# Streaming encoder block on eight cores: chains 4 to 7 in one batch, 12 to 15 in two pairs, instruction orders redrawn

### What is the reference?

```python
h = rmsnorm(x, norm_g)
q, k, v, z_a, u_b, v_b, z_b, g_a, g_b = split(h @ w_in)      # 1024 -> 5632
# stick-breaking attention, 8 heads of 64, per query t over keys s < t:
z = (q * 64**-0.5) @ k.T
log_keep  = where(s < t, log_sigmoid(-z), 0)
log_stick = reverse_cumsum(log_keep) - log_keep
w   = where(s < t, exp(log_sigmoid(z) + log_stick), 0)
y_a = (w @ v) * silu(z_a)
# chunked spatial gating, 8 groups of 64, chunks of 128 positions:
y_b = gelu(u_b) * (w_spatial_masked @ layernorm(gelu(v_b)) + b_spatial) * silu(z_b)
merged = sigmoid(g_a) * (y_a @ w_up_a) + sigmoid(g_b) * (y_b @ w_up_b)
out = rmsnorm(x + merged @ w_out, final_norm_g)
```

### Which lines change?

`batches` is grouped otherwise. Before, the batches had 16 units each from chain 4 to 15, apart from the pairs 8 and 9, 10 and 11 with 24. Now chains 4 to 7, 12 and 13, 14 and 15 make three batches of 32 units; 22 batches are left of 25. The number of steps `z` and `c` stays, but their order in `ENT` follows from the batches: `kl` puts min(8, half a batch, slots left) score units of the next batch ahead of the carries. After a batch of 32 that is 4, after one of 16 it is 8. The four order strings are all drawn anew, in their full length; the first runs of the one of TensorE stand here.

```diff
 PE_ORDER = unpacked(
-    "15fafaf2afafa3fa2f2af2a3f2a3f2a11fa23f2afa5fa2f2a5fafa3fa2fafa2faoa2fafaf2afao2a2f2a2f2a2fafafaoa5f2"
+    "15fa3fafafaf2a2fa3fa2faf3a2fa12fafafa18f2a5fa5f2a3fa2f2a6fafa2fa3fa2f2a2f2afo2a3f2a3fao2afafaoafafa2"
...
-    batches = [[0, 1, 2, 3], [4, 5], [6, 7], [8, 9], [10, 11]] + [[c] for c in range(12, NCH)]
+    batches = [[0, 1, 2, 3], [4, 5, 6, 7], [8, 9], [10, 11], [12, 13], [14, 15]] + [[c] for c in range(16, NCH)]
     NBA = len(batches)
```

More of the change, by code:

```diff
@@ L33 @@
 PE_ORDER = unpacked(
-    "15fafaf2afafa3fa2f2af2a3f2a3f2a11fa23f2afa5fa2f2a5fafa3fa2fafa2faoa2fafaf2afao2a2f2a2f2a2fafafaoa5f2"
[L35 to L47, removed]
-ACT_ORDER = unpacked(
[L49 to L58, removed]
@@ L59 @@
-DVE_ORDER = unpacked(
[L60 to L73, removed]
@@ L74 @@
-SP_ORDER = unpacked(
[L75 to L78, removed]
+    "15fa3fafafaf2a2fa3fa2faf3a2fa12fafafa18f2a5fa5f2a3fa2f2a6fafa2fa3fa2f2a2f2afo2a3f2a3fao2afafaoafafa2"
@@ new lines @@
+    "f2a2f2afaf2afao2a2f2a7f2a5foa2fafo4f2a3fa2fa2f2af2o2a2fa3f2a4f2a2f2a4f2a2f2a2o2a5f2a2fa2f2a2o2a4f2a2"
+    "f2a7f2a4fa2fa3f2a4f2a2o2a2f2aoa6f2a2fa2f2a3f2a2o2a2f2a4f2a2f2ao12fa8fa5fa2fa6f2a3o2a3f2a3fa2f2a3f2a2"
+    "f2a2f2a2o2a5f2a4f2a4f2a2fao2a2f2a9f2a4fao2fa4fo2a2f2a2f2a2o2a2fo2a4f2a2f2a2f2afo2a3f2a4f2a3f2a2fo2a4"
+    "f2a3fa3foa2f2a4f2a3fafafafa3ofo2fa3f2a2faf2afafaoaf2ao2afa2fafao2a2f2a6f2a10f2a4fo2a4f2a2f2a4f2a2fo2"
+    "a3f2afo2a2f2afo2a2f2a7fafa2f2a2ofa2f2a3fa6f2a4fo2ao8f2a4f2afa2f2aoaf2a2o2f3a2faoafafof2afa2f2a2f2a3f"
@@ new lines @@
+    "2aof2a6f2a2f2a2fa2o4fafa5f2a2fa2fa3fa2f2a3o2a2f2a2f2a2faf2a3f2a2f2aof2afo2a6fafa13f2ao6f2a4f2a2f2afo"
+    "2a2fafaoa2f2aof2aoafao2a3f2a2fa8fa7fa3f2a6f2a2oa2fa3f2a2f2a2fo2a2f2afo2a2f2a3f2a2fo2a2f2ao5fafa2f2a3"
+    "f2a11f2o2a5fa3f2a4f2a2f2a2o2afafafafafao2afo2a4f2a3f2aof2a2f2a3f2a2o2a3f2a3fa2f2afoa2f2a2f2a2o2a2f2a"
+    "3f2a2f2a7f2af2afo3faoa2f2a2fao2a2f2aof2a4f2aof2a3f2a15fa2o2a2f2a2f2a3f2a5f3afafof2aoafafo2aoaf2a3f2a"
+    "2f2a7f2ao3f2a2o2a4f2a2f2a4f2a2fa6fa2fa3foa2f2aof2a6f2a2o2a3f2a2f2aof2a2f2a2f2a18fao2a2f2a2fo2a2f2a4f"
@@ new lines @@
+    "2a2fafo2f2ao2ao3afaoao2afa4f2a3f2a2o2a5fa2f2a4f2a3f2a6f2a12fafaf2ao3f2aof2a3f2afo2a3f2a2oa3f2a2f2a3f"
+    "a13f2a2o2a3f2a3f2a3f2aoaf3a5f3ao2fafaoaf2a7f2a2o2a3f2a4f2a2f2a2o2a5f2a2f2a2o2a3f2a2f2a3fa2f2a2fa4f2a"
+    "2f2ao3f2a4f2a2o4f2a3f2a3f2ao2f2a17fo2a4f2a2f2aoa2f2a2f2ao2fo2fa2f2a7f2a3fo3f2o8f5o33f")
+ACT_ORDER = unpacked(
+    "4r2erereareae5ar2e4a2eaea3eraerea2er2e2a2earea2erae2ae3ae2ae3ae6ar2aearae3a2e3ae2ar2a2e6ae2a2e4ae2ae"
+    "r2aerae8ae2ae2aeara2e2are2a2e2a2e5ae2ae2ae2ar2ae2ar4ae2ae2aereae3aer2a2e3a2e2arae2ae2ae6ae2ar2aerea2"
+    "eaeaer3eae3aeaer2arae2ae4ae6aere2a2e2a2e2ar2e3ae4aeae2aeae8ae4aeaea2e2ae2ae3ae3ae2ae2aeaeae2agergere"
+    "2g2ae5ae3ae2ae4g2ea2re3ae2ae3a2e4ae7aeae2aeae2a2e4a2e4a2e3ae3ae8ar2ar5ar2areae2g2e2g2aere2agege2ge2r"
+    "e2areae2a2e10aeae7aeae3a2e5aeae3a2e2ae2aeae4ae7ar4ar4ar4ara2eage2g2er2gr2ere3geaear2a2e2ae2ae2aeae12"
+    "aeaea2e2a2ea2e3ae2ae3aeae9ar4ar4ar3aeareaeage2geg2r2ege3graere2aea2eae2ae5ae12ae2ae2ae4ae2ae2ae3ae5a"
+    "e3aeae3aeae6ar9a2r5aeare2ae2gegeregre2ger2gare4a2e2a2e2ae4a2e13aeaea2e5a2e4a2e3aeae3a2e5ar3ar10ara2e"
+    "a2g2eger2gr2erge2gear2aeraeae2ae2ae4a2e14aeae2aeae4a2e2a2e4a2ea2e7ar6ar3ar2aearaeagerg3e3gegrg2a2e2a"
+    "2raea2e2ae3ae3ag4a2e4aeae6a2e3ae4ae2ae3ae3ae2aeae2ae8ar3ar2ar2aearaea2geg3er3g2eg2rg2eare2ae2ae2ae3a"
+    "eae2aeaeae4a9e4r")
@@ new lines @@
+DVE_ORDER = unpacked(
+    "6re4r3e3r2e3reper4p4er2ep2epe2r2erereprprpep2eprperpe5r3ep3exeperexerprpyxr2pr2pyepx3pr3pey3pe2pepep"
+    "r2e2pyex2erxperexrxeyexexpr2p2rpeyrperepepepxpexpyep5e2rperpe4pe2pr3pyxerxrxpepxeprp2eprpere2pyex2ex"
+    "e3per2e2rper3pre2pexrp2ep2epryexeprx2ep2erxepype2pexpr3prprpxpe2pe2prpepe2prperep2eyp2exexpexpex2ep2"
+    "xye2pepx3p2ep2e5p2epexp3r4prpy2pr2p2r2px2r4x2ep4rx5rp3rery3rerx2r3erpe3rpe3pe4per3pe4pepepxr2prepexy"
+    "e2pre2p2xpr2e2p2epxprpereprpx2erpeperpreprxep2epx4pxyrpxrprxp3rp2rpre2rpe2rp9rp2rep3rerprpryprprxexe"
+    "2r2e2rp2e4px2prp2erxexper4pey4per2epxpepxeprpxe3prerp2erpx2ereprpex2repe4prepypep2r2pxrx2rp3r2x2rper"
+    "p3re5rxp4rerp2re5rx3perer2e2reyepr4pepe4peperpxpepepxre2pxexprp2e2pxrpre3p3erprxpe2per3pereyrpere3pe"
+    "re2xprprxp2r2p3rx4rx2rep3re2rp3rp2rperpre5r2prxp2ere2rper4p2e2pyxpxexpex2rpxepe2pe2per4pr2px2pe4pe2p"
+    "rpepepy4p2er2e2rxpexepxrprx2epxp2e2r2perpep2rpxp2rx3rp3r2pr3pypep3rp2rpreprp6re2re5r2xe2x2ere3r3p2ep"
+    "2xepex3pr2e3pr4pr4pepepyrp2epre4pexererexperpexepxr2ep2rpxrepx2epeprx4p2rp5rpr2p3rp2rer2p2rp2rer2p3r"
+    "pre4re3ryr4xexr2ere2r2pepe2xpere6p2e2pry6peprpe3pe2prer4p2epr4e2rxpepxpepxperpxrexre2per3prepexpr2px"
+    "rprxp2r3prp2re2rp4rpe8rprprerp2rerpy3p3rpep2x3e4repexpxpepxpe2pr2p2expx2prperx2pe2pe2per3pere3py3prp"
+    "3ererpxpexexrprexepeprx2e2repx2rx2rprprpx2rpr2p2r2erp5rp4rp3rperprprpe4rp2epepye6p2rp3xr5xry2er2er2e"
+    "r2er2er2er2er2er2ererer2e3r2e2r")
@@ L79 @@
+SP_ORDER = unpacked(
+    "25fqd4fd2fd6f3q4fdfq3f2dyfy2df2z4fd2fqfyqfd2fqd3fdfzyfd5fdqd3fyz2fdzfd8fd4f2y2fzd2f2d2fd2fyd3f2d3fq3"
+    "fy2fq2z3fy7fdfdfdq7fd2fqy2fzdfy3f2zfydf2dfdzdf2d2fdfqd9fdyd2fdz3dfdfq2d2fqd2fdfy2fzdq2fq4fdyfqzyfdfd"
+    "f2d3fdf4dfzfd2fd2f2d2fdyzq5fydf2dqdf2dfzd4fqf2dfd4f3dq6fz3d2f2d2fd2yzq2d2fd2fq3dfdydz2fd3fd4fdfd2fzd"
+    "y3d3fdy2d3fd2fdzfqdfdfqdf2d4fyzyf2dfdfdfqfdf3d2fy5fzdfdfy2fd3f5dfdz2df2d2f2dfy2fd4fd2fz2dfd5fz2yfd4f"
+    "3dfd4f")
 BY_VECTOR = ()
```

### What did one profiled run look like?

How to read it: one execution, slowest core, us unless ns; L and a number is a source line. 1 busy time by engine, 2 the same in 40 slices (tenths; PEclk the granted TensorE clock), 3 DMA queues, 4 the chain that set the end, 5 groups by cost and what they waited for, 6 DMA issues and landing times.

```text
span 1386.6 us, 26337 instructions; the slowest of 8 cores (1374.7 to 1386.6 us)
## 1 busy us (share of the span) xinstructions
PE 1306.2 (94%) x7447; PEld 552.0 (40%) x7447; DVE 1118.4 (81%) x1522; ACT 1083.9 (78%) x1340; POOL 144.5 (10%) x153
## 2 busy tenths in 40 slices
PE   3798989999999999999999999998998999899996
PEld 2343434444443444344444434343443444344342
DVE  3347687858878879887999899989789899988975
ACT  2649978878889878986987997898779678776831
POOL 3100101010000101200110110020021002001201
PEclk9999999999999999999999999999999999999998
DMA  9847786889644346535545533554464345436652
GB/s 212 162 115 179 126 182 127 169 170 193 150 141 147 132 145 227 176 115 193 187 145 184 211 129 125 191 180 160 155 212 159 120 177 176 141 133 228 202 186 106
DMA packets 104891, 227.76 MB, mean 164 GB/s; under 512 B 25904, under 2 KB 70960, under 8 KB 97584
## 3 DMA queue, kind: packets, MB, share of 16 engines
q1 hardware_dynamic: 88080, 193.57, 44.2%
q0 software_dynamic: 16672, 32.51, 12.2%
HBM read 201.01 MB, written 52.30 MB: 183 GB/s over the span
## 4 chain that ended last, share of the span: by engine, by line
PE 75%; ACT 8%; issue 6%; DVE 5%; DMA 4%; POOL 0%; DVEq 0%; ACTq 0%; SPq 0%; POOLq 0%
PE ps L731 14%; PE lp L797 11%; PE ps L684 11%; PE ps L832 9%; PE ps L754 8%; PE ps L764 6%; PE ps L724 5%; PE ps L718 4%; ACT ring L1005 3%; PE ps L687 3%; DMA U<-x 2%; PE lp L813 2%; PE lp L803 2%; DVE ring L1342 1%; PE ps L667 1%
## 5 line engine op out<-in xcount | busy, mean ns | idle before, releaser
L1005 ACT ACTIVATE ring<-lp 128x1024 f16<-128x1024 f32 x576 | 565.3, 1027 | 105.3 <-PE lp L797 73.2
L1334 DVE TENSOR_TENSOR ring<-ring 128x1024 f16<-128x1024 f16 x516 | 352.3, 686 | 37.3 <-DVE ring L1334 25.6
L1342 DVE TENSOR_TENSOR ring<-ring,X 128x4096 f16<-128x4096 f16 x144 | 326.6, 2283 | 17.3 <-ACT X L1021 17.2
L731 PE MATMUL ps<-U 128*128 128x512 bf16 x1024 | 241.1, 380 | 0.4 <-ACT U L908 0.4
L797 PE MATMUL lp<-q,kT 64*128 64x512 bf16 x1152 | 215.4, 411 | 26.0 <-ACT ring L1005 22.0
L684 PE MATMUL ps<-U 128*128 128x512 bf16 x768 | 183.4, 386 | 2.7 <-DVE U L1182 2.3
L832 PE MATMUL ps<-ring,dvr 128*64 128x512 f16 x1152 | 145.8, 385 | 6.8 <-DVE ring L1342 5.7
L731 PEld LDWEIGHTS ps<-U 128*128 128x128 bf16 x1024 | 93.1, 98 | 127.2 <-issue 26.9
L797 PEld LDWEIGHTS lp<-q,kT 64*128 64x128 bf16 x1152 | 74.2, 138 | 170.6 <-issue 165.9
L754 PE MATMUL ps<-U 128*128 128x512 bf16 x512 | 123.0, 380 | 0.7 <-DVE U L1238 0.5
L764 PE MATMUL ps<-U 128*128 128x512 bf16 x512 | 118.9, 380 | 0.0
(11 more groups left out here) (87 smaller groups left out, 1351.1 us busy)
## 6 DMA issues: line engine op xcount, KB each, us to landing
U<-w_s SPq DMA_DIRECT2D x64, 768.0 KB, 5.1
U<-w_s SPq DMA_DIRECT2D x42, 1024.0 KB, 6.2
U<-x SPq DMA_DIRECT2D x60, 512.0 KB, 6.8
dvr<-dv_s SPq DMA_DIRECT2D x144, 128.0 KB, 5.3
out<-U POOLq DMA_DIRECT2D x32, 512.0 KB, 3.4
hT_s<-U SPq DMA_DIRECT2D x8, 1024.0 KB, 8.7
U<-hT_s SPq DMA_DIRECT2D x8, 1024.0 KB, 8.3
w_s<-wr POOLq DMA_DIRECT2D x16, 384.0 KB, 8.0
```

The source lines that it names most:

```text
L731: ins = e.matmul(ps, lhsT=w[:, o + c * 128:o + (c + 1) * 128], rhs=hT3[:, c, :], start=(c == 0), stop=(c == 7))
L1005: e.activation(out=ring[:, slot(k), :], in_=ZP[TICK["z", k] % 2], func=AF.Sigmoid, scale=-0.125).then_inc(a_sig, 1)
L1334: e.tensor_tensor(out=ring[:, slot(k), :], in0=ring[:, slot(k - 1), :], in1=ring[:, slot(k), :], op=ALU.mult).then_inc(v_pr, 1)
L1342: e.tensor_tensor(out=ring[:, k:k + 4, :], in0=ring[:, k:k + 4, :], in1=Xb[s % NX].unsqueeze(1).to_broadcast([128, 4, 1024]), op=ALU.mult) ...
```

### How fast was the old version?

| | |
|---|---|
| median of 3 runs | 1389.16 us (1386.91 to 1390.84) |
| the profiled execution | 1388.15 us, span 1386.6 us on its slowest core |
| spans of the eight cores | 1374.7 to 1386.6 us |
| mean granted clock of the cores | 0.988 to 0.992 |
| TensorE busy | 1306.2 us, 94% |
| VectorE busy | 1118.4 us, 81% |
| ScalarE busy | 1083.9 us, 78% |

### Faster or slower?

About level: a run takes 0.27% more time than it did.

The changed kernel takes 1392.70 us (median of 20 runs, the lowest 1389.11); in the same session the kernel before takes 1388.38 us (20 runs, the lowest 1386.02). The ratio is 1.0027, with a 95% interval of 1.0016 to 1.0037: slower by 3.7 us. The forecast was 4 us faster. The profiled execution took 1393.75 us; its spans are 1376.8 to 1392.1 us on the eight cores, with granted clocks of 0.987 to 0.993. The slowest core is now core 2; before it was core 7.

The account below looks back on a forecast made before the run. The prediction took TensorE to bound the kernel where the change acts, ScalarE close behind. From 1389.2 us, 5 us saved and 1 given back made 1385 us, with a range of 1372 to 1399 us.

Parts of the forecast that it names:

- TensorE bounds the stretch, ScalarE is close behind: From 110 to 470 us TensorE is busy 345.68 of 360 us, ScalarE 315.95; rearranging can return 14.3 us at most.
- Three batches fewer take six table switches away: At seams between batches, at most six switches of 1283 ns go, 7.7 us of ScalarE; gain 4 to 6 us.
- the waits that were to pay for it: From 100 to 620 us TensorE waited 12.9 us for sigmoids and Ln; three seams carry a third to a half.
- A batch of 32 units leaves four of the 36 ring slots: After a 32-unit batch, 4 sigmoids run ahead where 8 did; new waits cost up to 2 us.
- The redrawn orders move everything behind as well: Behind the change, new orders may give or take some microseconds; 22.0 us of waits for sigmoids are open to them.
- The sum: For the whole kernel, 5 us saved and 1 given back: 1389.2 - 4 = 1385 us.
- the fallen clock of 170 to 190 us: TensorE's clock of 0.83 in that stretch, taken as the model for holes where TensorE waits without filler.
- the missing slots of the ring: After each of three 32-unit batches, ScalarE would stand starved of slots for some 3 us.
- The strongest way to the other side: Behind the 32-unit batches, three holes at 5 us, less 4 saved: about 1400 us; slower by over 0.3% had 0.27.

### Why was the prediction wrong?

**The main cause.** Each engine runs its work in a fixed order, and the change redrew all four orders. From 226 to 330 us the new ones put entries that wait for a load or a store ahead of work that TensorE needed at once, and the transfers waited for took 6 to 18 us there, beside transfers of GpSimd that convert the weights of phase B to bfloat16. ScalarE takes its instructions strictly in order and stood for them 8.9 us in the mean of the cores, where it stood 1.4 us before; TensorE got 8.6 us behind. It takes both, the order and the lateness. With the old orders back from 215 us on, a load of x still took 16.5 us to land, yet TensorE gained 1.4 us on the kernel before from 226 to 330 us. With the conversions held back from 226 to 310 us and the same orders, ScalarE waited for no transfer, and TensorE gained 1.8 us on the kernel before, where it otherwise lost 8.0. With three of ScalarE's entries (two sums of squares that wait for a load of x, one emptied bank that waits for the store of dv, the differences of v) moved three or four places later, the kernel took 1386.17 us, 4.6 us less than the changed kernel by the ratios. That is not all of it: in the trace of that run 6.1 us are still lost from 226 to 330 us. TensorE's waits there are 6.7 us in the mean, where they were 8.4 in the changed kernel and 2.6 before. 2.7 of them, on every core, are for banks that VectorE empties, as VectorE's own order, left unchanged, stands first for the last of the moved sums of squares.

**TensorE bounds the stretch, ScalarE is close behind.** This held. What was lost from 226 to 330 us was lost as waits of TensorE, 2.6 us before and 8.4 us after in the mean of the cores, of which 6.5 us after for ScalarE and 1.7 us for VectorE (which waited for ScalarE), and as a lower clock behind them, 0.97 in the mean.

**Three batches fewer take six table switches away, 7.7 us of ScalarE; 4 to 6 us of it come back.** The six are gone (84 became 78), and ScalarE's busy time fell by 8.3 us. But the waits that were to pay for it, TensorE's for the sigmoids and for Ln from 100 to 620 us, are 11.7 us in the mean of the cores before and 12.4 us after. TensorE gained 4.7 us between 126 and 226 us, where chains 4 to 7 have their merged batch; its waits for sigmoids fell there from 3.6 to 1.1 us in the mean. With the merged batch and the new orders kept only up to 215 us, and all the rest as before, the kernel took 1382.67 us, a ratio of 0.9971 (interval 0.9958 to 0.9983): 4.0 us faster than before. That this is as much as the forecast said is in part luck. How much of it is the merging and how much the orders of that stretch is not settled: from 126 to 226 us ScalarE's waits for a late store or load also fell, from 3.4 to 1.7 us in the mean, and the new orders win 2.8 us by 110 us and lose them again by 126 us, where ScalarE waits for a store of dv. The forecast took the gain as coming from all three merged batches; the two pairs of chains 12 to 15, with all orders from 335 us on, gave none (ratio 1.0018, interval 1.0000 to 1.0036, with only that part of the change in place).

**A batch of 32 units leaves four of the 36 ring slots for the next batch's sigmoids, which costs up to 2 us.** The merged batch shows no such cost: with it in place and the old orders behind it, TensorE was 1.4 us further ahead at 330 us than at 226 us. For the pairs 12 to 15, 2.8 us were lost between 330 and 600 us in one trace; whether the slots or the order did that is open.

**"The redrawn orders move everything behind as well, and may give or take some microseconds."** This is the step that failed. The sum counted them as nothing, with 1 us given back in all. Their piece from 215 to 335 us alone is worth 0.50%, 6.9 us of loss: 1395.82 us with the new orders from 215 us on, 1389.69 us with them from 335 us on. The trace of before had the warning. Its chain of the work that ended last, from 100 to 320 us on core 7, has these two among its longest pieces (start, duration):

```profile
170.01 10.54 DMA dv_s<-U
...
238.14 17.17 DMA U<-x
```

The first is a store of dv, the second a load of x. The forecast read the fallen clock of 170 to 190 us as a sign of a starved TensorE, but did not ask what had starved it, and so took the missing slots of the ring for the danger and not the late transfers.

**The strongest way to the other side: three holes behind the merged batches, 1400 us.** Holes did come: from 226 to 330 us TensorE has one or two waits of 3.2 to 6.7 us on seven of the eight cores (2.6 us at most on the eighth), and the clock fell in that stretch on six (0.83 from 250 to 270 us on the slowest core). But they go back to loads and stores and not to the slots, and not behind the merged batches: with chains 4 to 7 left in two batches, the stretch from 226 to 330 us still lost 5.9 us.

**Why the transfers are late.** With the conversions held back from 226 to 310 us, a load of x landed in 4.0 us in place of 13.9, a store of dv in 2.2 in place of 8.0, ScalarE waited for DMA on no core, and TensorE was busy 83.28 of 84 us with the order that otherwise leaves it 76.12. The Trainium skill, "DMA: Bandwidth & Descriptors", section on queues, rings and completion order, says that each DMA engine takes turns between the queues that have work for it, packet by packet. The trace agrees as far as it goes: the two queues, that of GpSimd with 53.4% and the other with 33.7% of the engines' time from 226 to 250 us, run side by side, and the loads of the second slow down while the first has work. The Trainium skill, "PSUM — Partial Sum Buffer", section "Engine vs sequencer instructions", calls the queues of ScalarE, VectorE and GpSimd strictly first in, first out; the timelines agree, as two banks that were to be emptied stood behind one load for 4.95 us of ScalarE's idle time.

### What carries over to other kernels?

Where engines follow fixed orders, an entry that waits for DMA is worth as much as the work put behind it: ask of each how late its transfer lands in the trace, not in the median, and put it behind the entries that the bounding engine waits for. A change of grouping that brings new orders with it is two changes, and the orders can be the larger one; cutting over from one to the other at a point of equal progress prices them apart. Orders of several engines fit each other: a sum of squares moved later on ScalarE became a wait of VectorE, and by it one of TensorE, as VectorE's order was left as it was. After such a move, look at every engine that reads the moved result.

### What did the runs show of the hardware?

- A load of x of 512 KB took 17.2 us to land beside the conversions of weights and 4.0 us (median of two) without them; stores of 128 KB (q) took 14.2 and 2.5 us. The medians over the whole kernel (6.8 us for the loads of x before) show neither.
- A switch of ScalarE's table costs 1283 ns and nothing more here: the load at 251.01 us stands 0.02 us behind the activation ahead of it, and the next activation starts at 252.30 us. The Trainium skill, "ScalarE: Activation LUTs", section "What ACT_TABLE_LOAD costs", has 1283 ns for the load as well, but adds a drain to come to some 2.66 us for a switch; this trace shows no such time, and the measurement decides.
- The granted clock fell in stretches in which TensorE had waited, on core 2 to 0.83 of full speed in the mean of 250 to 270 us, behind a wait of 5.8 us; so it was part of the time at its lower level of 1.2 GHz in place of 2.4 GHz. It did not fall each time: core 4 waited 3.5 us at 248 us and had a clock of 1.00 from 226 to 330 us. With the conversions held back, and the waits gone, it was 1.00 on core 7 from 226 to 310 us.
